# Scores times tokens in an encoder kernel: two heads at a time, seven block products for eight

**Profile.** The page is one execution under the profiler, slowest core; times in us unless marked ns, Lnnn a source line. Parts: engine busy times, 40 slices in busy tenths (PEclk is TensorE's granted clock), DMA queues, the critical chain, the costliest instruction groups (busy, mean ns, idle before and its releaser), DMA issues.

```text
span 971.3 us, 13261 instructions; the slowest of 8 cores (967.1 to 971.3 us)
## 1 busy us (share of the span) xinstructions
PE 954.0 (98%) x5393; PEld 917.4 (94%) x5393; DVE 569.8 (59%) x798; ACT 479.0 (49%) x686; POOL 0.9 (0%) x8
## 2 busy tenths in 40 slices
PE   8999999999999999999999999999999999999997
PEld 8999999999999999999999999999999998778775
DVE  5975455555545565462578465554332457887786
ACT  5765443444524454352454445543221434879875
POOL 0000000000000000000000000000000000000000
PEclk9999999999999999999999999999999999999999
DMA  9534323234232353351430444446432349429995
GB/s 283 174 109 130 110 87 109 73 124 130 87 109 66 109 173 109 109 173 44 136 126 9 134 139 153 137 145 195 128 120 79 109 143 297 138 99 288 324 321 175
DMA packets 37932, 138.46 MB, mean 143 GB/s; under 512 B 4720, under 2 KB 5104, under 8 KB 37360
## 3 DMA queue, kind: packets, MB, share of 16 engines
q1 hardware_dynamic: 37584, 137.06, 45.3%
q10 hardware_dynamic: 288, 0.55, 0.2%
HBM read 137.07 MB, written 0.52 MB: 142 GB/s over the span
## 4 chain that ended last, share of the span: by engine, by line
PE 81%; DVE 8%; DMA 7%; ACT 3%; SPq 0%; issue 0%; DVEq 0%; ACTq 0%
PE bank L739 26%; PE bank L741 26%; PE bank L740 26%; DMA w_raw<-in_w_units 5%; DMA x_rest_in<-in_x_rest 2%; DVE w_cut_lo L1458 1%; DVE w_cut_lo L1459 1%; DVE w_cut_late_lo L1459 1%; DVE w_cut_late_lo L1458 1%; PE bank L1099 1%; ACT w_cut_late_hi L1193 1%; ACT s_t L1363 0%; DVE w_cut_behind_lo L1459 0%; PE bank L764 0%; ACT h_rest_hi L1205 0%
## 5 line engine op out<-in xcount | busy, mean ns | idle before, releaser
L1458 DVE TENSOR_TENSOR w_cut_lo<-w_raw,w_cut_hi 128x1024 fp32r<-128x1024 f32 x127 | 154.9, 1225 | 98.6 <-ACT w_cut_hi L1193 98.4
L1193 ACT ACTIVATE w_cut_hi<-w_raw 128x1024 fp32r<-128x1024 f32 x127 | 132.6, 1050 | 50.8 <-PE bank L741 41.2
L739 PE MATMUL bank<-h_win_hi,w_cut_hi 128*128 128x384 f32 x224 | 76.0, 339 | 0.0
L740 PE MATMUL bank<-h_win_lo,w_cut_hi 128*128 128x384 f32 x224 | 75.4, 337 | 0.0
L741 PE MATMUL bank<-h_win_hi,w_cut_lo 128*128 128x384 f32 x224 | 75.4, 337 | 0.0
L739 PE MATMUL bank<-aT_hi,w_cut_hi 128*128 128x384 f32 x216 | 72.9, 337 | 0.0
L740 PE MATMUL bank<-aT_lo,w_cut_hi 128*128 128x384 f32 x216 | 72.8, 337 | 0.0
L741 PE MATMUL bank<-aT_hi,w_cut_lo 128*128 128x384 f32 x216 | 72.8, 337 | 0.0
L739 PE MATMUL bank<-hT_hi,w_cut_hi 128*128 128x384 f32 x180 | 60.9, 338 | 0.4 <-DVE hT_lo L1459 0.4
L740 PE MATMUL bank<-hT_lo,w_cut_hi 128*128 128x384 f32 x180 | 60.5, 336 | 0.0
L741 PE MATMUL bank<-hT_hi,w_cut_lo 128*128 128x384 f32 x180 | 60.5, 336 | 0.0
(11 more groups left out here) (376 smaller groups left out, 2631.2 us busy)
## 6 DMA issues: line engine op xcount, KB each, us to landing
w_raw<-in_w_units SPq DMA_DIRECT2D x163, 512.0 KB, 3.8
w_late<-in_w_units SPq DMA_DIRECT2D x40, 512.0 KB, 10.3
w_raw<-in_x_units SPq DMA_DIRECT2D x32, 512.0 KB, 3.6
x_rest_in<-in_x_rest SPq DMA_DIRECT2D x2, 1280.0 KB, 15.9
w_cut_in<-in_w_units SPq DMA_DIRECT2D x4, 512.0 KB, 5.9
dist<-in_dist SPq DMA_DIRECT2D x1, 1536.0 KB, 22.4
x_res<-in_x_win SPq DMA_DIRECT2D x1, 1536.0 KB, 11.4
w_late_in<-in_w_units SPq DMA_DIRECT2D x3, 512.0 KB, 6.3
```

The source lines that it names most:

```text
L739: pe.matmul(dst, stat[0], mov[0], start=first, stop=False)
L740: pe.matmul(dst, stat[0], mov[1], start=False, stop=False)
L1193: act.activation(unit(u, slice(None))[0], raw(u), ACT.Copy, scale=1.0 if scale is None else scale) \
L1458: return dve.tensor_tensor(dst, src, hi.bitcast(f32), ALU.subtract)
```

**Timings so far.**

| | us |
|---|---|
| time, median of 3 runs | 971.33 (971.16 to 972.42) |
| profiled execution | 973.04, its span 971.3 |
| TensorE busy (matmuls) | 954.0 (98%), 5,393 instructions |
| VectorE busy | 569.8 (59%) |
| ScalarE busy | 479.0 (49%) |
| GpSimd busy | 0.9 (0%) |
| HBM read, written | 137.07 MB, 0.52 MB |
| one 512 KB unit of tokens, issue to landing | 3.6 |

**Task.**

```python
proj = rms_norm(x, g_pre_mix[0]) @ w_in              # q, k: 4 heads x 256; v, gate: 4 heads x 512
# per head: o_t = sum_{s<=t} gf^(t-s) (q_t.k_s) v_s + sum_{s>t} gb^(s-t) (q_t.k_s) v_s
o = o * lax.rsqrt(jnp.mean(o * o, axis=-1, keepdims=True) + EPS)
return (jax.nn.silu(g) * o) @ w_out
# then x + norm, up, relu^2, down, norm; then the attention layer and its MLP
```

**Change tried.** For a pair of heads a, b the scores A (two heads side by side) and the tokens x are seen as 2 x 2 blocks, and their product is formed by seven block products in seven steps, with sums and differences of blocks as operands. Each step is four blocks of columns with four triples each. The results are put together in `c_all`, then scaled and cut into `axT` for the values. Both heads' scores now precede the token steps, with the keys and queries of b and some gates between. Sums of blocks of x (four of them, in two halves) are made once by GpSimd, from loads of its own, and stored in device memory (`left_sums`), from where they come back as ordinary units. The 2 x 14 units of tokens replace 32.

```diff
+PAIRS, STEPS = RH // 2, 7
+LEFT = {0: (0, 0), 2: (0, 1), 6: (1, 1)}
+LEFT_SUMS = (1, 3, 4, 5)
+GOES_ON = {2: 0, 5: 3, 6: 4}     # step 2 goes on in the banks of step 0, ...
...
+    for pair in range(PAIRS):
+        a, b = 2 * pair, 2 * pair + 1
+        if pair:
+            gate(a, 0)
+        head_scores(a)
+        for u in range(2):
+            query(b, u)
+        for u in range(2):
+            keys(b, u)
+        head_scores(b)
+        for dt in range(1, 4) if pair else (3,):
+            gate(a, dt)
+        for step in range(STEPS):
+            for c in range(4):
+                job(("X", pair, step, c), ("X", pair, step, c // 2))
+        head_values(a)
+        gate(b, 0)
+        job(("R", "col", a))
+        gate(b, 1)
+        job(("R", "row", a))
+        gate(b, 2)
+        if pair + 1 < PAIRS:
+            gate(b, 3)
+            head_outputs(a)
+            head_values(b)
+            query(b + 1, 0)
+            job(("R", "col", b))
+            query(b + 1, 1)
+            job(("R", "row", b))
+            keys(b + 1, 0)
+            head_outputs(b)
+            keys(b + 1, 1)
+        else:
+            head_outputs(a)
+            head_values(b)
+            job(("R", "col", b))
+            gate(b, 3)
+            job(("R", "row", b))
+            head_outputs(b)
...
+def beside():                    # where ScalarE and VectorE take the new work
+    ops = {}
+    for pair in range(PAIRS):
+        a, b = 2 * pair, 2 * pair + 1
+        for name, some in (("Q", b, 0), (0, 1, 2)), (("Q", b, 1), (3, 4, 5)), (("K", b, 0, 0), (6, 7)):
+            ops[name] = [("MK", b, j) for j in some]
+        ops["K", b, 0, 1] = [("ME", b)]
+        for i in range(4):
+            ops["S", b, 2 * i + 1] = [("T", pair, i)]
+        ops["S", b, 0] = [("B", pair, 0)]
+        if pair == 0:
+            ops["K", b, 1, 1] = ops.pop(("S", b, 0))
+        ops["S", b, KT - 1] += [("B", pair, 1)]
+        ops["X", pair, 0, 1] = [("T", pair, 4)]
+        ops["X", pair, 1, 1] = [("T", pair, 5)]
+        for step in range(2, STEPS):
+            ops["X", pair, step - 2, 3] = [("B", pair, step)]
+        for c in range(4):
+            ops["X", pair, STEPS - 1, c] = [("AX", a, 2 * c), ("AX", a, 2 * c + 1)]
+            ops["O", a, c] = [("AX", b, 2 * c), ("AX", b, 2 * c + 1)]
...
+            for u in range(4, len(UNITS)):       # SyncE's loads
+                if UNITS[u] == ("X", 0, 1, 0):
+                    sp.wait_ge(left_stored, 16 * 8)
...
+            pool.wait_ge(x_summed, 3)            # GpSimd
+            for t in range(2):
+                if t:
+                    pool.wait_ge(left_stored, 16 * 4)
+                for i, block in enumerate(((0, 0), (0, 1), (1, 0), (1, 1))):
+                    pool.dma_start(left[i][:, :], x_units[left_unit(block, t)]).then_inc(left_loaded, 16)
+                pool.wait_ge(left_loaded, 16 * 4 * (t + 1))
+                pool.tensor_tensor(left[4][:, :], left[0][:, :], left[2][:, :], ALU.subtract).then_inc(left_made, 1)
+                store_left(t, 1, 4, 4)
...                                              # three more sums, each stored
+            def mix_tokens(n, pair, step, c):    # TensorE
+                start(n); unit_ready(u)
+                if c == 0:
+                    pe.wait_ge(b_ready, STEPS * pair + step + 1)
+                dst, b_part = bank(n)[:, 0:WIN], b_pairs[pair][step % 2]
+                for s in range(4):
+                    stat, mov = unit(u, part(2 * s + c % 2)), cut(b_part, s)
+                    ...three matmuls
...
+            def round_part(_, pair, step):       # ScalarE, job B
+                if step == 0:
+                    read_out(act, JOB["S", 2 * pair, KT - 1])
+                    if pair:
+                        job_ended(act, JOB["K", 2 * pair + 1, 1, 2])
+                    else:
+                        act.wait_ge(left_stored, 16 * 8)
+                elif step == 5:
+                    read_out(act, JOB["S", 2 * pair + 1, KT - 1])
+                if step in (1, 3, 4, 6):
+                    act.wait_ge(t_made, 6 * pair + {1: 4, 3: 4, 4: 5, 6: 6}[step])
+                if step > 1:
+                    job_ended(act, JOB["X", pair, step - 2, 3])
+                act.activation(b_pairs[pair][step % 2][0][:, :, :], b_source(pair, step), ACT.Copy).then_inc(hi_done, 1)
+            def mix_tokens(n, pair, step, c):    # ScalarE: steps 0 and 2 copied from the bank to c_all
+            def mixed(_, h, c):                  # ScalarE, job AX: axT_hi = c_all * gain
...
+            def score_sums(_, pair, i):          # VectorE, job T: differences of score blocks, in place and in t_part
+                if i < 2:
+                    if pair == 0:
+                        dve.wait_ge(left_stored, 16 * 8)
...
+            def part_rest(_, pair, step):        # VectorE, job B
+                minus(lo[:, :, :], b_source(pair, step), hi[:, :, :]).then_inc(b_ready, 1)
+            def mix_tokens(n, pair, step, c):    # VectorE: steps 1, 3, 4, 5, 6
+                dve.tensor_tensor(c_part(*dst), c_part(*src), bank(n)[:, 0:WIN], ALU.add).then_inc(evacuated[BANK[n]], 1)
+            def mixed(_, h, c):                  # VectorE, job AX
+                minus(lo, c_part(h % 2, c), hi, gains[:, 0, c:c + 1]).then_inc(ax_ready, 1)
```

More of the change, by code:

```diff
@@ L100, in schedule, with query, head_scores, head_values @@
     job(("Q", 0, 1), ("Q", 0, 1))
[L101 to L108, removed]
+    def query(h, u):
+        job(("Q", h, u), ("Q", h, u))
+    def head_scores(h):
         for j in range(KT):
             job(("S", h, j))
[L111 to L121, removed]
+    def head_values(h):
@@ L122, in schedule, with head_outputs @@
         for dt in range(4):
             job(("V", h, dt), ("V", h, dt))
[L125 to L141, removed]
+    def head_outputs(h):
@@ L142, in schedule @@
         for k in range(KT):
             job(("O", h, k), ("O", h, k // 2))
[L144 to L149, removed]
+    gate(0, 0)
+    job(("N0", "col"))
+    gate(0, 1)
+    job(("N0", "row"))
+    gate(0, 2)
+    for pair in range(PAIRS):
[37 more added lines that the diff above has]
+            head_outputs(b)
@@ L254 @@
 SLOTS = ([("w_cut", i, None, len(UNITS)) for i in range(WS)]
-         + [("behind", i, ("X", RH - 2, KT - 1), len(UNITS)) for i in range(WS_BEHIND)]
-         + [("in_rest", i, ("K", RH - 1, 1, 2), U["UP", 4]) for i in range(3)]
+         + [("behind", i, ("K", RH - 1, 1, 2), len(UNITS)) for i in range(WS_BEHIND)]
+         + [("in_rest", i, ("X", PAIRS - 1, STEPS - 1, 3), U["UP", 4]) for i in range(3)]
          + [("in_h", i, ("UP", FB - 1), U["AK", 0]) for i in range(3)]
@@ L277 @@
 CUT_AT = {("G", 0, 0): (None, False), ("G", 0, 1): (None, False), ("G", 0, 2): (None, False),
[5 rows of a table removed]
+          ("Q", 1, 0): (("G", 0, 2), True), ("Q", 1, 1): (("S", 0, 1), True), ("K", 1, 0): (("S", 0, 3), True),
+          ("K", 1, 1): (("S", 0, 5), True),
+          **{("X", 0, 1, t): (("G", 0, 3), True) for t in range(2)},
+          **{("X", 1, 0, t): (("G", 2, 1), True) for t in range(2)}, ("X", 1, 1, 0): (("G", 2, 2), True),
[2 rows of a table added]
           ("O", 3, 2): (("V", 3, 1), True), ("O", 3, 3): (("V", 3, 1), True), ("UP", 0): (("V", 3, 2), True),
@@ L289 @@
           ("AQ", 0, 2): (("N2post", "row"), True), ("AQ", 0, 3): (("N2post", "row"), True)}
[L290 to L291 removed]
+LATER = {}
+HELD = {("Q", 0, 0): ("Q", 0, 1)}
 EARLY_UNITS = U["AQ", 1, 0]
@@ L308, in cut_places @@
     return places
+def beside():
[18 more added lines that the diff above has]
+            ops["O", a, c] = [("AX", b, 2 * c), ("AX", b, 2 * c + 1)]
+        if pair + 1 < PAIRS:
+            for k in range(4):
+                ops["O", a, 4 + k] = [("MK", b + 1, 2 * k), ("MK", b + 1, 2 * k + 1)]
+            ops["V", b, 1] = [("ME", b + 1)]
+    return ops
 def turns(later={}):
-    places, order = cut_places(later), []
+    places, order, ops = cut_places(later), [], beside()
     for at, n in list(enumerate(TAKEN))[TAKEN.index(JOB["N0", "col"]):TAKEN.index(JOB["N2post", "row"]) + 1]:
@@ L392 @@
         users[BANK[n]] = users[BANK[n]] + [n]
+    elif name[0] == "X" and name[2] in GOES_ON:
+        m = JOB["X", name[1], GOES_ON[name[2]], name[3]]
+        BANK[n], BEFORE[n] = BANK[m], [m]
+        users[BANK[n]], since[BANK[n]] = [n], n
     else:
@@ L409, in __call__, with left_unit, build @@
         self.eng.wait_ge(self.sem, self.n)
-def build(nc, w_units, x_units, x_win, x_rest, dist_in, a_dist_in, q_scale_in, gains_in, post_mix1, post_mlp1,
+def left_unit(block, t):
+    return (2 * block[0] + block[1]) * 2 + t
+def build(nc, w_units, x_units, left_sums, x_win, x_rest, dist_in, a_dist_in, q_scale_in, gains_in, post_mix1, post_mlp1,
           decay_fwd, decay_bwd, sinks, out):
@@ L465, in build @@
     arena = at[0]
-    aT = pair("aT", [P, KT, WIN], operand0)
-    mix = pair("mix", [P, 4, WIN], operand0)
```

(139 more changed lines are left out.)

33 lines of the change are left out of this document (15 added, 18 removed), and 7 rows, old and new, of the table CUT_AT.

**Predicted.** TensorE's stream of matmuls was taken to bound the kernel: 971.3 us before, minus 17.0 for 96 matmuls removed, plus 3.0 for short waits, gives 957.3 us, range 953.5 to 970.

**Outcome.** Faster: a run takes 0.59% less time than it did.

| | before | after |
|---|---|---|
| time, median (runs) | 971.25 us (971.06 to 972.42, 4) | 965.98 us (965.15 to 966.81, 4) |
| ratio | | 0.9941, interval 0.9929 to 0.9954 |
| spans of the eight cores in the profiled execution | 967.1 to 971.3 us | 958.7 to 964.5 us |
| median span of a core | 968.4 us (profiled execution) | 961.55 us (four executions) |

The account below looks back on a forecast made before the run.

Parts of the forecast that it names:

- TensorE bounds the kernel here: In both token windows: TensorE busy without a gap, 98% of the span, longest wait for another engine 1.8 us.
- the 96 matmuls removed are worth 17.0 us: Scores times tokens: 768 matmuls become 672; the 96 removed, at 0.177 us each, save 17.0 us, all on the path.
- VectorE and ScalarE have room in the steps: Token steps of 8.5 us: added rounding and rests, roughly 3.5 us per half part, fit; VectorE busy 7 to 8 us.
- GpSimd's two rounds "may just fit" by about 93 us: GpSimd's loads, sums and stores, from 42.5 us, may be done when ScalarE reaches the first half part; no cost added.
- the strongest way to a slower kernel: GpSimd's rounds end near 115 us, ScalarE and keys stand over 20 us, time 977 us; slower by over 0.2%: chance 0.11.
- short waits of 3.0 us: A few short waits at the starts of token steps and of the values, VectorE being nearly full: 3.0 us added.

**Why the prediction was wrong on the size of the gain.**

**The main cause.** The change gained 5.3 us (971.25 to 965.98) and not 14.0 because TensorE stands idle before the scores of the second head, 4.4 to 10.8 us by core and 10.8 on the slowest, and then runs for 4 to 5 us at or near half clock. ScalarE, which works in order, has the rounding of the first half part of the scores ahead of the last piece of that head's keys, and that rounding waits for GpSimd's last store of a token sum. With only this rounding moved behind the keys and all of GpSimd's work kept, a core at the median took 955.35 us and not 962.2, and the time fell from 967.0 to 961.2 us beside a kernel before of 972.5.

**Right: TensorE bounds the kernel here, and the 96 matmuls removed are worth 17.0 us.** The kernel before with just 96 matmuls left out took 16.5 us less, by the median span of cores 0 to 3.

**Right: VectorE and ScalarE have room in the steps.** I had VectorE at 7 to 8 of 8.5 us in a step; it was at 5.0 to 7.5, and TensorE was busy all 8.50 us in each window.

**The step that failed: GpSimd's two rounds "may just fit" by about 93 us.** The prediction gave this chain no sum, and the forecast put its cost at nothing. ScalarE did come to the half part at 92.6 us, but the last sum landed at 102.5 us on the slowest core. The chain took 60 us from 42.5 us on: four loads until 55.2, four sums with their stores issued until 68.6, the landing of the stores until 75.7, the second loads until 86.5, four sums and the last landing until 102.5. The only price at hand was 3.6 us for a 512 KB load, which I called one alone; it is the median of SyncE's 32 loads of tokens in the stream of the kernel before. Those issued by GpSimd took 7.6 us at the median, four of them 12.6 and 10.7 us from issue to the first sum. The landing of the last store of a round took another 7.1 and 3.3 us. A sum, for which no row of before had a price, is 2.4 us, eight of them 19.3. The prediction named this chain as the strongest way to a slower kernel, with an end near 115 us and a chance of 0.11; what came is the case between, a wait of half that length.

**Also missed: the clock.** I priced idle time at its length. After the 10.8 us the first 15 matmuls took 4.85 and not 2.6 us, 2.2 us more; over the eight cores it was 1.4 to 2.3 us more. The Trainium skill, "TensorE: Matmul & The Clock Gate", Part 1, has the idle array at 1.2 GHz and the busy one at 2.4 GHz; the trace agrees, with a granted clock of 0.50 after the pause and 1.00 from 112 us on.

**Right in size only by sum: short waits of 3.0 us.** I put them at the starts of steps and of the values, where none of note came up in the changed kernel. Two of 1.25 us came instead, one for each pair of heads (the first is part of the long wait), where nothing stands between a head's keys and its scores any more: the last key piece is finished, then rounded and its rest taken, and only then can the scores start. Before, a gate stood there. That 2.5 is near 3.0 is luck.

**The sum.** For a core at the median: 17.0 gained, minus 6.3 us of idle time (the median of the eight), minus about 2 for the clock, minus 1.25 for the second wait of keys, is 7.45 us; measured 968.4 to 961.55, 6.85 us. On another chip, with 7.6 us of idle time at the median, the same sum is 6.15 us, measured 968.8 to 962.2, 6.6 us. The time follows the slowest core, which in the profiled execution is the one that waited longest, hence 5.3. With the rounding moved, the median core gained 13.45 us; the two waits of 1.25 us explain 2.5 of the 3.05 missing to 16.5. The slowest core still had 3.85 us of idle time at the second step in the profiled execution. With GpSimd's loads, sums and stores left out, a core took 4.2 us more than the kernel before with 96 matmuls fewer; beyond the two waits, 1.7 us of it are not explained, and the profiled executions put them behind the retention mixer.

**What to carry to other kernels.**

A saving of matmuls on a full TensorE was worth its spacing here to within half a microsecond in 17; what has to be priced is the longest new chain that ends in an in-order queue, from its first transfer to the instruction that waits for it, at the durations of that queue under load. Where such a wait can't be shortened, look at what stands behind it in the same queue: moving it behind the work that feeds TensorE next was worth 5.8 us here, without a microsecond less of work. On eight cores take the slowest core's chain, not the typical one: its last store was issued at 93.3 to 100.7 us by core here, and the slowest core sets the time.

**What the runs showed of the hardware.**

GpSimd's sums slowed VectorE's cuts, and the sums kept their length. The timeline of VectorE in the changed kernel while GpSimd makes its first round of sums, of which three begin at 58.45, 61.75 and 65.10 us and take 2.41 to 2.46 us each (2.35 to 2.43 in the second round):

```profile
58.51 3.44 DVE L1593 TENSOR_TENSOR w_cut_lo<-w_raw,w_cut_hi 128x1024 fp32r<-128x1024 f32 x1 [1.54 <-ACT w_cut_hi L1299]
...
62.93 2.37 DVE L1593 TENSOR_TENSOR w_cut_lo<-w_raw,w_cut_hi 128x1024 fp32r<-128x1024 f32 x1
65.22 1.13 DVE L1677 SCALAR_TENSOR_TENSOR a_all<-bank,col,mask 128x384 f32<-128x384 f32 x2
66.27 2.37 DVE L1593 TENSOR_TENSOR w_cut_lo<-w_raw,w_cut_hi 128x1024 fp32r<-128x1024 f32 x1
68.57 1.13 DVE L1677 SCALAR_TENSOR_TENSOR a_all<-bank,col,mask 128x384 f32<-128x384 f32 x2
69.62 1.21 DVE L1593 TENSOR_TENSOR w_cut_lo<-w_raw,w_cut_hi 128x1024 fp32r<-128x1024 f32 x1
```

A cut alone takes 1.21 us. One that starts while a sum is under way ends about 1.1 us after the sum, as if it had waited for the sum's end: the sum begun at 65.10 ends at 67.55, and the cut begun at 66.27 at 68.64. The cut begun at 58.51, right behind a sum, took 3.44 us. The Trainium skill, "SBUF — State Buffer", "Who interferes with whom", says that a VectorE instruction with two inputs in SBUF contends with a GpSimd one that reads SBUF, and that the later of the two waits until the first is done. The trace agrees for these cuts. The products with one operand in a bank kept their 1.13 us for two, both while a sum was under way (at 65.22) and with none (at 68.57). What the longer cuts cost in time no run separates, but it is little: with GpSimd's work taken out altogether a core at the median was only 0.3 us faster than with the rounding moved.
